# Seven past tiles of the first value unit moved beside the first forget unit; its own tile, queries and gate as units of their own

## The chip, the cores and the metric

The kernel runs on the 8 cores of one Trainium2 chip. Each core computes the same layer for another 128 of the 1024 tokens; no core talks to another. The time is that of the device, in microseconds, of the slowest core. Three runs of the kernel before gave 936.34, 937.36 and 938.38 us, a median of 937.36 us.

## What is computed

```python
D_MODEL, SEQ = 2048, 1024
mod = silu(c) @ w_ada + b_ada            # w_ada: 2048 x 6144
shift, scale, gate = split(mod, 3)
h = layernorm(x) * (1 + scale) + shift
rq, rk, rv, rg, hq, hf, hi, hg = split(h @ w_in)
ret = rmsnorm(retention(rotary(rq), rotary(rk), rv)) * silu(rg)      # 4 heads
f = lb + (1 - lb) * sigmoid(hf)                                      # 8 heads of 128
S_t = diag(f_t) S_(t-1) + (1 - f_t) hi_t^T ;  o_t = S_t^T hq_t
hgo = rmsnorm(o) * hg_norm_w * silu(hg)
y = concat(ret, hgo) @ w_out
x = layernorm(alpha * x + gate * y) * ln_w + ln_b
```

All is float32. Matrix products are made of three passes: each operand is split into a high part (rounded to float32r) and a low part (the rest), and high x high, high x low and low x high are added (PARTS in the code).

## The kernel before, in words

A core needs the state of all tokens before its own, so it holds h for eight tiles of 128 tokens: seven past tiles (NPRE) and its own, the last.

**Start.** x comes in eight tiles, is normalised, and turned on TensorE. w_ada's shift and scale columns come in 32 tiles of 1 MB (ada on SyncE, two transfers each), four to a block j of 256 channels, through four buffers (ABUFS). Of each tile VectorE multiplies and adds three of four row blocks (ada_add, ADA_DVE, L1405), and TensorE multiplies the fourth (mod_direct). mod_sums folds VectorE's sums over partitions, mod_columns (L1447, L1448) makes shift and scale of block j, ScalarE then modulates two of sixteen row groups of h and rounds them (L1048, L1050), and low_h (L1454) makes the low part. A buffer is loaded anew when VectorE (ada_used) and TensorE (ada_pe_used) are both done with it (L550).

**Units.** The input projection is cut in units of 8 steps; a step takes one slot of a ring of 8 slots (w_raw) for each column block of 256 columns and 256 rows of w_in. An "all" step multiplies all eight tiles (all_step), an "own" step the own tile alone (own_step, 6 matmuls of 256 columns). Units of before, in order: hf 0 (forget, all tiles, transposed: 24 matmuls of 512 columns a step), hq 0 (queries, own tile), hi 0 (values of all tiles, 48 matmuls of 256 columns, with the own tile's gate beside), then hf n with its queries and hi n with its gate for n = 1 to 3, then the retention units and the output projection. Each slot is rounded by ScalarE (w_hi, L1040), then its rest made by VectorE (w_lo, L1436), up to 7 slots ahead (AHEAD, splits_at). The gate columns of w_ada go through the same ring, one slot a step for 64 steps from hi 0 on, and VectorE adds them (gate_add).

**Unit 0.** It runs while w_ada arrives. Behind each of its four banks in step kp stands the direct multiplication of one w_ada tile of block kp + 2, and behind the step mod_sums(kp + 2). The last two steps have neither.

**Head pair n** has a chain over the engines: exponentials of the forget banks (forget_exps), logarithms (forget_logs, L1196 to L1199), keys (forget_keys, L1204 to L1216), scans on VectorE (running_decay, cumulate_logs), decayed keys on GpSimd (decay_keys), turned keys on TensorE (kturn, L869), levels, scores, state, output, mix. For pair 0 its first part lies beside the steps of hi 0, its second beside hf 1. The order on each engine is written out by hand (chains, SIDE_JOBS). In PSUM, `main` holds four banks for the "all" parts, `own` one, and sc0, sc1 and aux serve side jobs; w_ada's sums lie in sc0 and sc1.

## Time and profile before

| what | us |
|---|---|
| median of three runs | 937.36 |
| the profiled execution | 945.45 |
| its span, slowest core (7) | 943.6 |
| spans of the eight cores | 915.7 to 943.6 |
| TensorE busy, core 7 | 878.0 (93%) |
| VectorE busy | 538.3 (57%) |
| ScalarE busy | 378.1 (40%) |
| GpSimd busy | 159.1 (17%) |
| transferred | 147.20 MB, mean 156 GB/s |

PE is TensorE's matmul stream, PEld its weight loads, DVE VectorE, ACT ScalarE, POOL GpSimd, SP SyncE, which issues nearly all transfers. "PEclk" is the granted share of TensorE's full clock of 2.4 GHz; 0.50 is 1.2 GHz. Busy shares are averages over stages with different limits, so the rows below are taken by stage. Matmuls are pipelined: from the start of one to the start of the next is what it costs, and its own length is longer.

### The profile page before, as it was taken

Reading aid. Unit: us, or ns where it says so; the run is one execution under the profiler, and the core shown is the slowest. Engines: PE = TensorE matmul, PEld = TensorE weight load, DVE = VectorE, ACT = ScalarE, POOL = GpSimd, SP = SyncE. Lnnn points to the kernel's source line nnn. Section 1 sums busy time; section 2 is a strip of 40 time slices with the busy share of each in tenths; the row PEclk is TensorE's granted clock in tenths of the full one; section 3 lists DMA queues with packets and bytes.
Section 4 is the critical chain, followed back from the end, with each engine's and each line's share of the span. In section 5 each row is a group of like instructions: output and inputs, shape, how many; then the busy total and the mean of one; then the engine's idle time right before and its main releaser. Section 6 shows DMA issues by size and latency. Waiting matters only on the chain. (4 is left out here: it accounts for less than half of the span.)

```text
span 943.6 us, 13961 instructions; the slowest of 8 cores (915.7 to 943.6 us)
## 1 busy us (share of the span) xinstructions
PE 878.0 (93%) x5553; PEld 803.1 (85%) x5553; DVE 538.3 (57%) x890; ACT 378.1 (40%) x619; POOL 159.1 (17%) x186
## 2 busy tenths in 40 slices
PE   2648999999999999999999999999999999999994
PEld 2647878899988999889988899999999788878783
DVE  6857657446453364332734337454738657675787
ACT  3622332564222642246222463224434545443771
POOL 0000000002300032000500006062511622220250
PEclk9855687799999999999999999999998998999888
DMA  9988899153424343444333343335348254542891
GB/s 286 310 245 243 243 271 307 57 166 102 123 80 134 102 132 92 112 113 123 108 116 95 118 124 112 124 108 164 110 125 257 86 178 131 157 124 75 270 344 74
DMA packets 126961, 147.20 MB, mean 156 GB/s; under 512 B 7832, under 2 KB 104432, under 8 KB 125488
## 3 DMA queue, kind: packets, MB, share of 16 engines
q1 hardware_dynamic: 125664, 142.80, 50.6%
q0 software_dynamic: 512, 3.41, 0.9%
q8 instruction: 44, 0.72, 0.3%
q10 hardware_dynamic: 720, 0.10, 0.1%
q14 instruction: 21, 0.17, 0.1%
HBM read 145.23 MB, written 1.05 MB: 155 GB/s over the span
## 5 line engine op out<-in xcount | busy, mean ns | idle before, releaser
L1436 DVE TENSOR_TENSOR w_low<-w_raw,w_high 128x512 fp32r<-128x512 f32 x232 | 171.0, 764 | 212.4 <-ACT w_high L1040 212.1
L1040 ACT ACTIVATE w_high<-w_raw 128x512 fp32r<-128x512 f32 x238 | 146.2, 628 | 267.5 <-DMA w_raw<-w_in 260.5
L666 PE MATMUL main<-w_high,h_hi 128*128 128x256 f32 x768 | 220.8, 288 | 0.3 <-DVE v_buf L1494 0.3
L666 PE MATMUL main<-w_high,h_lo 128*128 128x256 f32 x768 | 219.0, 285 | 0.0
L666 PE MATMUL main<-w_low,h_hi 128*128 128x256 f32 x768 | 218.9, 285 | 0.0
L666 PEld LDWEIGHTS main<-w_high,h_hi 128*128 128x128 f32 x768 | 149.4, 195 | 0.5 <-issue 0.5
L666 PEld LDWEIGHTS main<-w_low,h_hi 128*128 128x128 f32 x768 | 149.5, 195 | 0.0
L666 PEld LDWEIGHTS main<-w_high,h_lo 128*128 128x128 f32 x768 | 149.4, 195 | 0.0
L666 PE MATMUL main<-h_hi,w_high 128*128 128x512 f32 x256 | 110.9, 433 | 0.3 <-DVE v_buf L1494 0.3
L666 PE MATMUL main<-h_hi,w_low 128*128 128x512 f32 x256 | 107.5, 420 | 0.0
L666 PE MATMUL main<-h_lo,w_high 128*128 128x512 f32 x256 | 107.1, 419 | 0.0
L1939 POOL COPY k_own<-g_k 128x128 f32<-128x128 f32 x8 | 4.4, 546 | 507.3 <-DVE g_s L1635 507.3
L1405 DVE SCALAR_TENSOR_TENSOR ada_sum<-ada_in,vecs,ada_sum 128x512 f32<-128x512 f32 x80 | 55.6, 747 | 33.8 <-DMA ada_in<-w_ada 33.8
L666 PEld LDWEIGHTS main<-h_hi,w_low 128*128 128x128 f32 x256 | 52.3, 204 | 12.1
L666 PEld LDWEIGHTS sc<-vecs,ada_in 128*128 128x128 f32 x256 | 47.7, 267 | 16.8 <-DMA ada_in<-w_ada 13.3
L666 PEld LDWEIGHTS main<-h_hi,w_high 128*128 128x128 f32 x256 | 52.4, 204 | 9.7 <-issue 0.5
L666 PEld LDWEIGHTS main<-h_lo,w_high 128*128 128x128 f32 x256 | 52.2, 204 | 9.3
L1048 ACT ACTIVATE lnx_t<-lnx_t,vecs 128x1024 f32<-128x1024 f32 x16 | 19.7, 1234 | 90.7 <-DVE vecs L1448 90.7
L666 PE MATMUL own<-w_high,h_hi 128*128 128x256 f32 x192 | 54.7, 285 | 1.1 <-DVE w_low L1436 1.1
L666 PE MATMUL sc<-vecs,ada_in 128*128 128x1 f32 x256 | 43.7, 294 | 12.2 <-DMA ada_in<-w_ada 12.2
L666 PE MATMUL own<-w_low,h_hi 128*128 128x256 f32 x192 | 54.6, 285 | 0.0
L666 PE MATMUL own<-w_high,h_lo 128*128 128x256 f32 x192 | 54.6, 284 | 0.0
(306 smaller groups left out, 1581.5 us busy)
## 6 DMA issues: line engine op xcount, KB each, us to landing
w_raw<-w_in SPq DMA_DIRECT2D x216, 256.0 KB, 3.5
ada_in<-w_ada SPq DMA_DIRECT2D x64, 512.0 KB, 7.7
w_raw<-w_ada SPq DMA_DIRECT2D x64, 256.0 KB, 3.0
x_in<-x SPq DMA_DIRECT2D x8, 1024.0 KB, 17.0
ew_raw<-w_out SPq DMA_DIRECT2D x30, 256.0 KB, 6.8
x_raw<-x SPq DMA_DIRECT2D x16, 448.0 KB, 3.9
w_raw<-w_out SPq DMA_DIRECT2D x22, 256.0 KB, 7.9
xw_raw<-w_out SPq DMA_DIRECT2D x6, 256.0 KB, 6.9
```

The source lines that it names most:

```text
L666: return nc.tensor.matmul(*a, skip_group_check=True, **k)
L1040: fn(high_of(step), raw_of(step), ACT.Copy).then_inc(w_hi_ready, 1)
L1048: fn(lnx_t[:, k, :], lnx_t[:, k, :], ACT.Identity, bias=shift_t[:, k:k + 1], scale=scale1_t[:, k:k + 1])
L1405: stt(out=acc, in0=w, scalar=c_k, in1=acc, op0=ALU.mult, op1=ALU.add).then_inc(ada_used, 1)
L1436: tt(low_of(step), raw_of(step), high_of(step).bitcast(F32), ALU.subtract).then_inc(w_lo_ready["dve"], 1)
L1939: nc.gpsimd.tensor_copy(k_own[:, cc * P:(cc + 1) * P], g_k[:, cc, OWN])
```

## The change

A new kind of step, "early", is put behind each "all" step of unit 0: it multiplies the seven past tiles by the first value columns and accumulates them in the banks own, sc0, sc1 (two tiles each) and aux (one). w_ada's sums move to aux, 32 columns behind that tile. The unit hi 0 is gone; in its place come hv 0 (values, own tile) and hg 0 (gate, own tile) after hq 0, each of 8 steps with 6 matmuls. VectorE copies the four banks out (read_early) ahead of its work in hq 0.

Other parts that go with it: the loads of the ring stand two by two behind each block of w_ada (16 in the start instead of 12). Of the first eight w_ada tiles TensorE multiplies two row blocks, later one of every second tile (ON_PE), and all of it after both wide parts of a step. mod_direct and mod_sums of block j wait for mod_ready. The chain of head pair 0 moves: exponentials, logarithms and keys into hq 0 (steps 0, 2, 5), scans into hv 0 (step 4), the rest into hf 1, its mix into hi 1. The gate columns start in hf 1, two a step there. k_dec of pair 0 has a place of its own. Pairs 1 to 3, the retention part and the output stay.

```diff
-ADA_DVE = 3
...
 UNIT.append(("hq", 0, None, C_HQ))
-UNIT.append(("hi", 0, C_HI, C_HG))
+UNIT.append(("hv", 0, None, C_HI))
+UNIT.append(("hg", 0, None, C_HG))
...
-GATE_UNIT, GATE_BLOCKS = UNIT_NO["hi", 0], D // 512
+SECOND_HALF = (("hv", 0), ("rg", 0), ("rg", 1), ("rg", RET_HEADS - 1))
+
+
+GATE_UNIT, GATE_BLOCKS = UNIT_NO["hf", 1], D // 512
...
+        if _u == 0:
+            RING_STEPS.append(("early", 0, _kp))
...
+        if GATE_UNIT <= _u <= UNIT_NO["rk", 0]:
+            _first = sum(len(gates) for gates in GATE_AT.values())
+            GATE_AT[_u, _kp] = [_first + g for g in range(2 if _u == GATE_UNIT else 1)]
+            RING_STEPS += [("gate", 0, g) for g in GATE_AT[_u, _kp]]
...
-START_SPLITS = STEPS + 2
-START_LOADS = 4
+START_SPLITS = 2 * STEPS + 2
+
+ON_PE = {i: (2, 3) if i < 8 else (3,) if i % 2 else () for i in range(32)}
+ON_DVE = {i: [kk for kk in range(4) if kk not in ON_PE[i]] for i in range(32)}
+DVE_BY = {i: sum(len(ON_DVE[j]) for j in range(i + 1)) for i in range(32)}
+PE_BY = {i: sum(len(ON_PE[j]) > 0 for j in range(i + 1)) for i in range(32)}
...
+for _u, _step, _jobs in (
+        (0, 0, ("qturn", "kturn0", "kturn1")), (0, 1, ("kturn2", "kturn3")),
+        (0, 4, ("scores0",)), (0, 5, ("scores1", "hg_state")), (0, 6, ("hg_o",)), (1, 1, ("mix",))):
+    for _job in _jobs:
...
-                sp.wait_ge(ada_used, ADA_DVE * (i - ABUFS + 1))
-                sp.wait_ge(ada_pe_used, i - ABUFS + 1)
+                sp.wait_ge(ada_used, DVE_BY[i - ABUFS])
+                sp.wait_ge(ada_pe_used, PE_BY[i - ABUFS])
...
-        for i in range(4):
-            ada(i)
-        sp.dma_start(masks[:], masks_dram).then_inc(tables_in, 16)
-        for step in RING_STEPS[:RING]:
-            ring_load(step)
-        for i in range(4, 8):
-            ada(i)
-        issued = RING
-        for j in range(2, NK // 2):
+        for j in range(NK // 2):
             for i in range(4 * j, 4 * j + 4):
                 ada(i)
-            if j >= START_LOADS:
-
-                ring_load(RING_STEPS[issued])
-                issued += 1
-        for step in RING_STEPS[issued:]:
+            if j == 0:
+                sp.dma_start(masks[:], masks_dram).then_inc(tables_in, 16)
+            for step in RING_STEPS[2 * j:2 * j + 2]:
+                ring_load(step)
+        for step in RING_STEPS[NK:]:
...
-            if part == 0:
-                if j >= 2:
-                    pe.wait_ge(mod_ready, j - 1)
-                elif j == 0:
-                    pe.wait_ge(smalls_placed, 1)
-                    pe.wait_ge(cond_ready, 1)
+            if not ON_PE[i]:
+                return
+            if i == 0:
+                pe.wait_ge(smalls_placed, 1)
+                pe.wait_ge(cond_ready, 1)
+            if j:
+                pe.wait_ge(mod_ready, j)
...
-            for kk in range(ADA_DVE, 4):
+            for kk in ON_PE[i]:
...
-            pe.wait_ge(ada_used, 4 * ADA_DVE * (j + 1))
-            for i in range(4):
+            pe.wait_ge(ada_used, DVE_BY[4 * j + 3])
+            if j:
+                pe.wait_ge(mod_ready, j)
...
-                if u == 0 and kp < STEPS - 2:
-                    mod_direct(kp + 2, b)
+
+        def early_step(kp):
+
+            step = ("early", 0, kp)
+            slot, _ = ring_slot(step)
+            wait_lo(pe, step)
+            for b, bank in enumerate((own, sc0, sc1, aux)):
+                if b == 0 and kp == 0:
+                    pe.wait_ge(smalls_placed, 1)
+                elif b == 3:
+                    pe.wait_ge(mod_ready, min(kp + 2, NK // 2))
+                for ti in range(2 if b < 3 else 1):
+                    t = 2 * b + ti
+                    for kk in range(2):
+                        k = 2 * kp + kk
+                        for i, (hp, wp) in enumerate(PARTS):
+                            last = mm(bank[:, ti * W:(ti + 1) * W], h_part[hp][:, k, t * P:(t + 1) * P],
+                                      w_part[wp][:, slot, kk * W:(kk + 1) * W],
+                                      start=(k == 0 and i == 0 and ti == 0 and b < 3), stop=(k == NK - 1 and i == 2))
+                if kp == STEPS - 1:
+                    last.then_inc(early_done, 1)
+                elif b == 3:
+                    last.then_inc(w_used, 1)
...
+                pe.wait_ge(early_read, 1)
...
+                if u == 0:
+                    early_step(kp)
                 if own_col is not None:
                     own_step("own", u, kp)
                 if u in ALSO:
                     own_step("also", u, kp)
                 if u == 0 and kp < STEPS - 2:
+                    for part in range(4):
+                        mod_direct(kp + 2, part)
...
-            for step in RING_STEPS[0:2] if j == 0 else RING_STEPS[j + 1:j + 2]:
+            for step in RING_STEPS[2 * j:2 * j + 2]:
...
+                elif n == 2:
+                    forget_logs(0)
+                elif n == 5:
+                    forget_keys(0)
+            elif kind == "hg":
+                if n == 0:
+                    read_own(("hq", 0), q_raw[:])
+                    read_own(("hv", 0), v_buf[:, NPRE, :])
+            elif (kind, i) == ("hf", 1):
+                if n == 0:
+                    read_own(("hg", 0), g_raw[:])
+                elif n == 1:
+                    copy_hq(0)
+                    level_exps(0)
+                elif n >= 4:
+                    hi_chain(0, n - 4)
...
-                if i == 4 * j + 1:
+                if i == 4 * j:
                     mod_columns(j - 1)
-                    split_lo(RING_STEPS[0:2] if j == 1 else RING_STEPS[j:j + 1])
-            low_h(j - 1)
+                elif i == 4 * j + 2:
+                    low_h(j - 1)
+                    split_lo(RING_STEPS[2 * j - 2:2 * j])
...
+        def read_early():
+            for b, bank in enumerate((own, sc0, sc1, aux)):
+                tiles = 2 if b < 3 else 1
+                dve.wait_ge(early_done, b + 1)
+                nc.vector.tensor_copy(v_buf[:, 2 * b:2 * b + tiles, :],
+                                      bank[:, 0:tiles * W].rearrange("p (t n) -> p t n", t=tiles)).then_inc(early_read, 1)
...
+            if kind == "hq":
+                if n == 0:
+                    read_early()
+            elif kind == "hv":
+                if n == 4:
+                    running_decay(0)
+                    cumulate_logs(0)
+            elif (kind, i) == ("hf", 1):
+                if n == 0:
+                    level_args(0)
+                elif n == 1:
+                    copy_keys(0, 0)
+                    copy_keys(0, 1)
+                elif n == 2:
+                    copy_keys(0, 2)
+                    copy_keys(0, 3)
...
-            if (u, n) in GATE_AT:
-                gate_add(GATE_AT[u, n])
+            for gate in GATE_AT.get((u, n), ()):
+                gate_add(gate)
...
-            if kind == "hi":
+            if kind in ("hq", "hi"):
```

## Rows read from the trace of the kernel before

**Rows 1.** Spans and granted clock of cores 2 and 7.

```profile
core 2: 915.7 us, clock 0.953
core 7: 943.6 us, clock 0.917
```

**Rows 2.** Windows of core 7, cut at the borders of units (columns: first line).

```profile
core 7: us, PE busy (x) PEld busy (x) DVE busy (x) ACT busy (x) POOL busy (x), PEclk, DMA share, GB/s
79.05:188.77 109.72, 106.80 (x481) 93.12 (x482) 67.11 (x107) 38.33 (x41) 0.00 (x0) 0.71 0.74 221
188.77:195.84 7.07, 6.01 (x49) 5.80 (x48) 4.91 (x8) 5.35 (x10) 0.00 (x0) 1.00 0.65 199
195.84:250.48 54.64, 54.35 (x451) 54.18 (x449) 29.74 (x50) 25.82 (x34) 14.76 (x21) 0.98 0.43 119
```

**Rows 3.** Windows of core 7: one step of unit 0, and its last two.

```profile
97.49:114.75 17.26, 17.26 (x75) 15.17 (x74) 10.32 (x17) 5.01 (x5) 0.00 (x0) 0.60 0.77 231
...
176.17:188.77 12.60, 12.60 (x50) 10.24 (x50) 3.98 (x7) 8.27 (x11) 0.00 (x0) 0.86 0.08 22
```

**Rows 4.** Timeline of TensorE, core 7: the value unit.

```profile
195.84 0.28 PE L666 MATMUL main<-w_high,h_hi 128*128 128x256 f32 x1
...
201.60 0.28 PE L666 MATMUL own<-w_high,h_hi 128*128 128x256 f32 x1
...
235.55 0.93 PE L869 MATMUL sc<-ident,k_dec 128*128 128x128 f32 x7
```

**Rows 5.** Tile ada_in, core 7, 40 to 180 us: from issue to landing.

```profile
DMA to landing us min/median/max: 4.5/7.5/13.0
```

**Rows 6.** Timeline of TensorE, core 7, at half clock (start, length, what).

```profile
75.62 3.57 PE L666 MATMUL sc<-ones,ada_sum 128*128 128x1 f32 x16 [0.24 <-DVE ada_sum L1405]
79.05 0.77 PE L666 MATMUL main<-h_hi,w_high 128*128 128x512 f32 x1
...
81.76 1.70 PE L666 MATMUL sc<-vecs,ada_in 128*128 128x1 f32 x8
```

**Rows 7.** Timeline of TensorE, core 7, at full clock.

```profile
128.63 1.93 PE L666 MATMUL sc<-ones,ada_sum 128*128 128x1 f32 x16
130.42 0.48 PE L666 MATMUL main<-h_hi,w_high 128*128 128x512 f32 x1
...
131.89 0.95 PE L666 MATMUL sc<-vecs,ada_in 128*128 128x1 f32 x8
```

**Rows 8.** Windows of 1 us, core 7: busy TensorE, granted clock, transfers.

```profile
160.00:161.00 1.00, 1.00 (x6) 0.84 (x4) 0.00 (x0) 0.00 (x0) 0.00 (x0) 0.55 1.09 349
...
181.00:182.00 1.00, 1.00 (x6) 0.80 (x6) 0.74 (x1) 0.75 (x2) 0.00 (x0) 1.00 0.00 0
```

**Rows 9.** Page, part 2: GB/s moved in 40 slices of 23.6 us.

```profile
GB/s 286 310 245 243 243 271 307 57 166 102 123 80 134 102 132 92 112 113 123 108 116 95 118 124 112 124 108 164 110 125 257 86 178 131 157 124 75 270 344 74
```

**Rows 10.** Timeline of VectorE, core 7.

```profile
73.49 2.08 DVE L1405 SCALAR_TENSOR_TENSOR ada_sum<-ada_in,vecs,ada_sum 128x512 f32<-128x512 f32 x3 [2.40 <-DMA ada_in<-w_ada]
75.49 2.35 DVE L1454 TENSOR_TENSOR h_lo<-lnx_t,h_hi 128x1024 fp32r<-128x1024 f32 x2
...
190.68 4.91 DVE L1436 TENSOR_TENSOR w_low<-w_raw,w_high 128x512 fp32r<-128x512 f32 x8 [7.49 <-ACT w_high L1040]
...
221.87 3.93 DVE L1635 TENSOR_TENSOR_SCAN g_s<-g_s,ones 128x896 f32<-128x896 f32 x2
```

**Rows 11.** Timeline of TensorE, core 2: first matmul behind unit 0.

```profile
173.93 0.28 PE L666 MATMUL own<-w_high,h_hi 128*128 128x256 f32 x1
```

**Rows 12.** Timeline of ScalarE, core 7, value unit before (chain of head pair 0).

```profile
207.25 2.01 ACT L1196 ACTIVATE g_s<-g_s,ones 128x2048 f32<-128x2048 f32 x1
...
213.03 1.13 ACT L1040 ACTIVATE w_high<-w_raw 128x512 fp32r<-128x512 f32 x2
214.07 2.18 ACT L1204 ACTIVATE g_k<-g_k,vecs 128x1024 f32<-128x1024 f32 x2
...
219.26 1.31 ACT L1040 ACTIVATE w_high<-w_raw 128x512 fp32r<-128x512 f32 x2
```

More of the change, by code:

```diff
@@ L107 @@
             RING_STEPS.append(("also", _u, _kp))
-        if _u >= GATE_UNIT and _all is not None and len(GATE_AT) < GATE_STEPS:
-            GATE_AT[_u, _kp] = len(GATE_AT)
-            RING_STEPS.append(("gate", 0, GATE_AT[_u, _kp]))
-assert len(GATE_AT) == GATE_STEPS
+        if GATE_UNIT <= _u <= UNIT_NO["rk", 0]:
+            _first = sum(len(gates) for gates in GATE_AT.values())
+            GATE_AT[_u, _kp] = [_first + g for g in range(2 if _u == GATE_UNIT else 1)]
+            RING_STEPS += [("gate", 0, g) for g in GATE_AT[_u, _kp]]
+assert sum(len(gates) for gates in GATE_AT.values()) == GATE_STEPS
 LATE_OWN = [("own", LAST_OWN, _kp) for _kp in range(STEPS)]
 LATE_IN_G = 2
-GATE_SUM_AT = {at: n // NK for at, n in GATE_AT.items() if n % NK == NK - 1}
+GATE_SUM_AT = {at: gates[-1] // NK for at, gates in GATE_AT.items() if gates[-1] % NK == NK - 1}
 K_ORDER = list(range(NK // 2, NK)) + list(range(NK // 2))
@@ L183 @@
     if _kind != "gate":
-        _ends_bank = _kind == "out" and OUT_ORDER[_n][0] == K_ORDER[-1] or _kind in ("all", "own", "also") and _n == STEPS - 1
+        _ends_bank = (_kind == "out" and OUT_ORDER[_n][0] == K_ORDER[-1]
+                      or _kind in ("all", "early", "own", "also") and _n == STEPS - 1)
         USED_NO[_step] = None if _ends_bank or _kind in ("wa", "wb") else 1 + sum(v is not None for v in USED_NO.values())
@@ L368, in hymba_layer, with k_dec_of @@
     assert r_at <= A0 + NK * P * 2
-    k_dec, _ = place("k_dec", at, [P, 2, PRE])
+    k_dec_first, k_at = place("k_dec_first", A0, [P, 2, PRE])
+    assert k_at <= at
+    k_dec_later, _ = place("k_dec_later", at, [P, 2, PRE])
+    def k_dec_of(n):
+        return k_dec_later if n else k_dec_first
     mix_hi, _ = place("mix_hi", at, [P, NK, P], F32R)
@@ L591, in ring_load @@
                     sp.wait_ge(bank_done[OUT_ORDER[b_n][1]], ALL_NO[LAST_K] + 1)
-            if kind in ("all", "own", "also"):
-                col = ALSO[u] if kind == "also" else UNIT[u][2 if kind == "all" else 3]
+            if kind in ("all", "early", "own", "also"):
+                col = C_HI if kind == "early" else ALSO[u] if kind == "also" else UNIT[u][2 if kind == "all" else 3]
                 dst, src = raw_of(step).rearrange("p (k n) -> p k n", k=2), w_in_k[:, 2 * n:2 * n + 2, col:col + W]
@@ L868, in kturn @@
             for i, t in enumerate(range(4 * (part % 2), min(4 * (part % 2) + 4, NPRE))):
-                last = nc.tensor.transpose(bank[:, i * P:(i + 1) * P], k_dec[:, part // 2, t * P:(t + 1) * P], ident[:])
+                last = nc.tensor.transpose(bank[:, i * P:(i + 1) * P], k_dec_of(n)[:, part // 2, t * P:(t + 1) * P], ident[:])
             last.then_inc(filled[name], 1)
@@ L887, in hg_state @@
         def hg_state(n):
-            for b in range(4):
-                pe.wait_ge(bank_read[b], ALL_NO[UNIT_NO["hi", n]])
+            if n:
+                for b in range(4):
+                    pe.wait_ge(bank_read[b], ALL_NO[UNIT_NO["hi", n]])
+            else:
+                pe.wait_ge(early_read, 4)
+                pe.wait_ge(own_read, OWN_NO["hv", 0])
             wait_emptied(pe, "kturn2", n)
@@ L928, in side @@
                     pe.wait_ge(emptied[bank], SIDE_NO[job, i, bank] - 1)
+                else:
+                    pe.wait_ge(early_read, 4)
             JOBS[job](i)
@@ L1050, in _ @@
                 fn(h_hi[:, k, :], lnx_t[:, k, :], ACT.Copy).then_inc(h_made, 1)
-        w_hi(RING_STEPS[START_SPLITS - 1])
+        for step in RING_STEPS[NK:START_SPLITS]:
+            w_hi(step)
         act.wait_ge(h_ready, NK)
@@ L1395, in ada_add @@
                 dve.wait_ge(mod_done, i // 4 - 1)
[L1396 to L1400 removed]
+            first = DVE_BY[4 * (i // 4) - 1] if i >= 4 else 0
+            for n, kk in enumerate(ON_DVE[i]):
+                w, c_k = ada_in[i % ABUFS][:, kk, :], cond[:, 4 * (i % 4) + kk:4 * (i % 4) + kk + 1]
+                no = (DVE_BY[i - 1] if i else 0) + n
+                acc = ada_sum[(i // 4) % 2][(no - first) % 2][:]
+                if no - first < 2:
                     ts(acc, w, c_k, None, ALU.mult).then_inc(ada_used, 1)
@@ L1444, in mod_columns @@
             dve.wait_ge(mod_done, j + 1)
-            sums = (sc0, sc1)[j % 2]
+            sums = aux[:, W + 4 * j:W + 4 * j + 4]
             js = slice(2 * j, 2 * j + 2)
```

46 lines of the change are left out of this document (26 added, 20 removed).

## The prediction

> **What bounds the kernel now.** Time as a whole: the profiled execution took 945.45 us, its slowest core 943.6 us [rows 1]; the median of the runs shown is 937.36 us, so the profiled one is 8.1 us above it. I read first the spans of the cores, then windows of the slowest core cut at the borders of the units, then single instructions. From 195.84 us on TensorE hardly rests (54.35 of 54.64 us busy, at a granted clock of 0.98 [rows 2]), so work taken out of there is time gained. Unit 0, the first forget unit, is another matter: it holds 8 steps of 24 matmuls of 512 columns, and takes from 79.05 to 188.77 us, 109.7 us at a mean clock of 0.71, with the DMA engines 74% busy at 221 GB/s [rows 2]. Its last two steps, without w_ada sums between them, take 12.60 us at a clock of 0.86 [rows 3]: 10.8 us at full clock, 5.4 us a step. The six that feed w_ada take up to 17.26 us, at 0.60 [rows 3]. So the stage is not short of useful TensorE work; it is slow, since it waits for w_ada and runs at 1.2 GHz much of the time. That is room for other work, and the change puts seven tiles of the first value unit there.
>
> **What leaves the busy part.** The value unit's step is 48 matmuls of 256 columns: 195.84 to 201.60 us, 5.76 us or 0.12 us each [rows 4]. Seven tiles of eight are 42 of them, 5.04 us a step, 40.3 us over eight steps. They are not simply deleted: they return in unit 0, and what stays (own tile of queries, values, gate: 6 matmuls, 0.72 us a step) becomes three short units in a row.
>
> **Start of unit 0.** For the first eight w_ada tiles TensorE now multiplies two of four row blocks instead of one. A group of 8 records takes 1.70 us at half clock [rows 6], so 16 take some 3.3 us. Six of the eight early weight loads no longer stand ahead of the fifth w_ada tile. It can go when its buffer is free at some 47 us and lands by 53 to 55 us (landing takes 4.5 to 13 us, median 7.5 [rows 5]). The sums of block 0 end near 58 us, then four direct groups of 3.3 us (13.1) and the sums (3.57 us at half clock [rows 6]) give 74.5 us for the first wide matmul instead of 79.05: minus 4.5 us. The cover (w_ada lands earlier) gone, this is 0.
>
> **A step of unit 0 after the change.** At full clock TensorE needs 5.4 for the forget part, 5.0 for the value part, 1.9 for two direct groups (0.95 each) and 1.8 for the sums (128.63 to 130.42 us) [rows 7]: 14.1 us. All at half clock it is 10.8 + 9.0 + 3.4 + 3.6 = 26.8 us (10.8 is four times the 2.71 us from 79.05 to 81.76 us [rows 6]; 9.0 is 42 times 256 columns at 1.2 GHz, with the ratio of the 512-column ones). Which clock? The rows show it fall behind a block of narrow matmuls (0.55 at 160 us, right after sums) and return after unbroken wide ones (1.00 at 181 us, after 5 us of nothing else) [rows 8]. Today each 2.7 us of wide work is followed by 1.6 us of narrow work. Afterwards 10.4 us stand together and 3.7 us of narrow work stand together: it will fall once and return once a step. I take 5 to 7 us at half clock, 3.2 us lost: 17.3 us.
>
> The other loop is that of the w_ada buffers. Direct multiplication used to stand between banks; now all of a block's direct groups come after both wide parts, so buffers 1 and 3 come free once a step, together. Call that moment 0. Tile 1 of the next block lands at 6.5 us (between the least, 4.5, and the median, 7.5 [rows 5]), the next two 3.5 us apart: 10 and 13.5. (1.05 MB at the 310 GB/s of the page's second slice is 3.4 us, at the 245 of its third 4.3 [rows 9]; I take the lower, since the slices of 243 hold pauses in which TensorE held the buffers.) VectorE then adds 3 blocks (2.08 us [rows 10]) by 8.6, 4 blocks (2.7) by 12.7, does two h_lo (2.35 [rows 10]) and two splits (0.61 each, 8 in 4.91 us [rows 10]) by 16.3, and the last 3 by 18.3. The sums wait for that. TensorE meets the sums one step later, so with period P the wait is 18.3 - P, and P = 17.3 + 18.3 - P, or 17.8 us. VectorE's own work in it is 12.6 us and hides. The wait of the aux bank's early matmuls for mod_ready falls due some 9 us into a step, when it was met 6 us before: nothing. The second early load a step is 0.26 MB, in the 3.5 us slack before the next block's tile 0.
>
> First period 16.9 (no wait yet), five of 17.8, then two steps without w_ada: 10.4 + 3.3 for the clock, and 10.4. Together 130 us: unit 0 ends at 204.6 instead of 188.77, **plus 15.8 us on core 7**. The steps after the change are set by loops that are alike on every core, so I give all cores this end; core 2, whose unit 0 ends at 173.93 [rows 11], would be 30.7 us later there.
>
> **From unit 0 to the second forget unit.** Today 188.77 to 250.48: 61.7 us [rows 2]. After: three units of 8 x 0.72 = 17.3 us of TensorE, but ScalarE and VectorE come short. Set 0 at the end of unit 0. The exponentials of the forget banks start while the value part still runs and are done by 0. TensorE has eight loaded slots. ScalarE must then split weights at 0.53 each and, by its written order, do the forget logarithms behind the query unit's third step (207.25 to 213.03, 5.8 us [rows 12]) and the keys behind the sixth (214.07 to 219.26, 5.2 us [rows 12]). Before, each lay beside 6.5 us of TensorE work, here beside 0.72. Slot 23 comes free only at 0, lands at 3.2, so ScalarE starts the logarithms at 5.8, ends 11.6; three splits; keys to 18.3. TensorE stands still from 7.2 to 12.8 and from 15 to 19.6, ends the value unit at 21.7. The gate unit waits for two reads that ScalarE makes after its split of slot 38 (landing 24.6): 26.0. VectorE's two scans (3.93 us [rows 10]) and 0.8 more hold slot 36 until 29. At half clock for its first half after these rests the gate unit ends at 34.5. So 61.7 becomes 34.5: **minus 27.2**. The side jobs of head pair 0 that stood in the value unit move into the second forget unit, where TensorE has no rest to hide them: 14 key transposes (two groups of 7, the row of one shows 0.93 us with its tail [rows 4], some 0.8 without) and two of the queries (0.3) are **plus 1.9**. Their other ends keep three steps of distance, and GpSimd's key products, released by the scans at 28 us, are ready at 35, before the second forget unit's first step is over. Gate columns of w_ada now take 2 loads a step in that unit: 1.05 MB in 6.2 us, 170 GB/s, below the rates of the rows [rows 9]: nothing.
>
> **Sum.** Core 7 of this execution: +15.8 - 27.2 + 1.9 = -9.5, so 936 instead of 945.45. But part of core 7's lag is its slow clock in unit 0, which the change evens out: core 2, 915.7 us [rows 1], loses 30.7 - 25.3 = 5.4 us by the same sum, to 921, and is still not last. The core that ends last in a run at the median lies between; for it I take unit 0 to end at 184, +20.6 - 25.3 = -4.7. 937.36 - 4.7 = **932.7 us**.
>
> The clock fell after the sums (0.55 at 160 us [rows 8]). A rule of the Trainium skill speaks against this change ("TensorE: Matmul & The Clock Gate", HAM oscillation): matmul work that is cut by waits for a transfer re-enters the slow clock at every tile and pays each time. The trace agrees by that 0.55. Without such a fall the step would be (14.1 + 18.3) / 2 = 16.2 us and the time 925; with it, it is the 17.8 above.
>
> **Rivals.** (a) Forecast, 45%: 928 to 937. (b) The cheap case, 25%: the clock is back after 3 us and rings land early, P 16.4 (minus 7), or the three short units need 31 (minus 3): 924. For it: the wide block is three times as long as today's. (c) The slower case, 20%: the buffer loop. Direct multiplication stands behind both wide parts, so buffers 1 and 3 stay shut all that time, and the transfers pause once the open ones are full. If a tile of 1.05 MB takes 4.3 us, as at 245 GB/s [rows 9], 4.5 tiles' worth a step are 19.4 us of transfer, with some pause 20: 2.2 more in five periods, +11 from there, 944 us. It decides from P = 18.7 on (the gain of 4.7 is gone), and is slower by a measurable amount from 19.1. Against it: in the slow slices TensorE held buffers back. (d) 8%: P near 18.7, no gain: 937. (e) 2%: the clock never comes back inside a step, P 26.8, +45, 978 us; against it the row of 181 us [rows 8].
>
> **How the numbers follow.** 0.2% or 1.9 us is about what can be told from no change. (b) and 35 of the 45 points of (a) are faster: 0.60. Ten points of (a) and (d) are the same: 0.18. (c) and (e): 0.22. Range: P from 16.2 (minus 8) to 19.4 (plus 8) and the section from 31 to 38 (minus 3.5 to plus 3.5), not both at their ends: 921 to 943.
>
> **What would show it.** First wide matmul at 74 to 76 us; steps of unit 0 17 to 18.5 us apart; unit 0 over at 200 to 208 on all cores, closer together than the 174 to 189 of now; TensorE idle twice in the three short units, behind ScalarE's L1196 group and L1204 group; second forget unit at 236 to 242 on core 7. Wrong if the clock in unit 0 stays near 0.6, if DMA share in it is above 0.95 with steps of 20 us, or if the three short units take under 28 or over 40 us.

## The result, and the profile after

The changed kernel takes 950.87 us (median of four runs, 947.96 to 966.95); the kernel before, on the same chip, 937.87 us (median of four). The ratio is 1.0123, with an interval of 1.007 to 1.0176. (In some executions of any of these kernels one die or both show a lower granted clock; the ratios leave those out, so that a median over all runs can lie elsewhere, and of `e_buf5`, all of whose six executions were of this kind, cores 4 to 7 alone are used.) The forecast was 932.7 us, range 921 to 943, with slower at 0.22. It was wrong in its sign, and the time lies outside its range.

The first view is that of the cores (span, mean granted clock), of the changed kernel; it answers to [rows 1]:

```profile
core 2: 934.4 us, clock 0.928
core 3: 950.5 us, clock 0.916
...
core 7: 924.8 us, clock 0.943
```

The profiled execution took 952.26 us. Core 7, the slowest before (943.6), is now among the fastest; core 3 ends last, and core 2 has gone from 915.7 to 934.4. The mean of the eight spans goes from 928.7 to 935.8 us, +7.1. Between the two profiled executions (945.45 and 952.26) the difference is 6.8 us; between the medians it is 13, since the profiled execution of before lay 8 us above its median. I explain the 7.1 us, which both traces show core by core. More executions say the same of the mean and add the spread: over 21 executions of the kernel before, the mean of the eight cores is 928.1 us and the slowest core's time lies 9.7 us above it; over three of the changed kernel these are 936.4 and 13.5 us. So some 8 us are paid by every core, and some 4 by a slowest core that lies further from the mean.

The second view is windows cut at the borders of the units, as in [rows 2]: unit 0 with its value part, then the three short units, on core 7, and the same two on core 3.

```profile
core 7: us, PE busy (x) PEld busy (x) DVE busy (x) ACT busy (x) POOL busy (x), PEclk, DMA share, GB/s
75.95:201.80 125.85, 121.84 (x722) 110.40 (x722) 80.62 (x128) 47.03 (x55) 0.00 (x0) 0.87 0.72 220
...
201.80:236.70 34.90, 23.97 (x146) 23.20 (x145) 23.70 (x30) 22.14 (x30) 6.94 (x6) 0.71 0.53 161
```

```profile
core 3: us, PE busy (x) PEld busy (x) DVE busy (x) ACT busy (x) POOL busy (x), PEclk, DMA share, GB/s
78.57:217.80 139.23, 130.66 (x721) 118.33 (x722) 80.77 (x128) 47.09 (x55) 0.00 (x0) 0.80 0.66 198
217.80:253.60 35.80, 23.87 (x146) 22.90 (x145) 23.18 (x30) 22.03 (x30) 6.92 (x6) 0.71 0.52 156
```

The short units take 35 to 36 us on both: that saving is there. Unit 0 is what differs: 125.9 us on core 7, 139.2 on core 3. On core 3 TensorE stands idle for 8.6 of them, has the lower clock (0.80), and the DMA engines move less (share 0.66, 198 GB/s). All three are worse together, and the bytes are the same on both cores, so a lower rate may be only the longer time; which is the cause and which the result the experiments have to tell.

Means over the eight cores, each read from the timeline of TensorE (first wide matmul; first matmul of the own bank behind unit 0's value part; first of the second forget unit; end of the span):

| | before | after | difference |
|---|---|---|---|
| first wide matmul | 76.5 | 77.6 | +1.1 |
| end of unit 0 (with value part) | 181.35 | 210.8 | +29.4 |
| second forget unit begins | 242.4 | 246.2 | +3.8 |
| from there to the end | 686.3 | 689.6 | +3.3 |
| span | 928.7 | 935.8 | +7.1 |

So 29.4 us were paid in unit 0, 25.6 got back in the short units, and 3.3 paid behind them; the forecast had 20.6, 27.2 and 1.9.

**Where a step loses its time.** These are waits of core 3: first the DMA queue's own (60 to 200 us), then VectorE's and TensorE's (78 to 195 us), of the kernel after (total, times, longest).

```profile
SPq L570 <- PE aux L680: 34.4, 7, 9.5
```

```profile
DVE ada_sum L1474 <- DMA ada_in<-w_ada: 26.7, 11, 6.4
...
PE aux L680 <- DVE ada_sum L1474: 8.4, 2, 4.2
```

Line 570 is the wait of `ada(i)` for TensorE's direct multiplication. In the kernel before the same wait of core 3 is this:

```profile
SPq L550 <- PE sc L666: 51.2, 19, 4.0
```

Its total was larger before, but it came 19 times and never lasted over 4.0 us; now it comes seven times and lasts up to 9.5. (The kernel before also has longer waits of the queue for slots of the ring, up to 11.3 us on core 3; they come at 161 us and later, when its last w_ada tile has been issued.) Behind a long wait for TensorE the transfers stop, VectorE waits for them (26.7 us), and TensorE waits for VectorE (8.4 us in two waits). One such step, from the timeline of TensorE on core 3 (start, length):

```profile
131.66 2.18 PE L680 MATMUL aux<-vecs,ada_in 128*128 128x1 f32 x16
133.69 3.21 PE L680 MATMUL aux<-ones,ada_sum 128*128 128x1 f32 x16
...
150.96 1.02 PE L680 MATMUL aux<-vecs,ada_in 128*128 128x1 f32 x8 [0.17 <-DMA ada_in<-w_ada]
156.17 2.08 PE L680 MATMUL aux<-ones,ada_sum 128*128 128x1 f32 x9 [4.19 <-DVE ada_sum L1474]
```

Windows of 2 us and the timeline of VectorE show what came between:

```profile
132.00:134.00 2.00, 2.00 (x17) 2.00 (x17) 1.32 (x3) 0.00 (x0) 0.00 (x0) 0.81 0.01 2
134.00:136.00 2.00, 2.00 (x12) 2.00 (x12) 0.89 (x2) 0.00 (x0) 0.00 (x0) 0.54 0.17 26
136.00:138.00 2.00, 2.00 (x8) 1.81 (x8) 0.23 (x2) 0.80 (x1) 0.00 (x0) 0.50 0.82 203
...
154.00:156.00 2.00, 0.00 (x0) 0.00 (x0) 2.00 (x4) 0.00 (x0) 0.00 (x0) 0.69 0.97 268
```

```profile
143.59 2.08 DVE L1474 SCALAR_TENSOR_TENSOR ada_sum<-ada_in,vecs,ada_sum 128x512 f32<-128x512 f32 x3 [6.43 <-DMA ada_in<-w_ada]
147.92 2.74 DVE L1474 SCALAR_TENSOR_TENSOR ada_sum<-ada_in,vecs,ada_sum 128x512 f32<-128x512 f32 x4 [2.25 <-DMA ada_in<-w_ada]
150.57 2.35 DVE L1523 TENSOR_TENSOR h_lo<-lnx_t,h_hi 128x1024 fp32r<-128x1024 f32 x2
152.84 1.29 DVE L1505 TENSOR_TENSOR w_low<-w_raw,w_high 128x512 fp32r<-128x512 f32 x2
154.05 2.07 DVE L1474 SCALAR_TENSOR_TENSOR ada_sum<-ada_in,vecs,ada_sum 128x512 f32<-128x512 f32 x3
```

The direct block ends at 133.8 us. Just then the DMA engines stand still (share 0.01, 2 GB/s): every open buffer is full, the rest are behind TensorE. Traffic is above 200 GB/s only in the window from 136. SP issues the two halves of tile 1 at 132.8 and 133.3 us, as soon as the first eight direct records are done, and those of tile 2 from 133.9 us on; the second half of tile 1 lands behind the first half of tile 2 (143.6 and 143.3 us). So tile 1 is there 9.8 us after the end of the block, tile 2 14.1 us after it, and VectorE is done at 156.1, 22.3 us after it. The prediction had 6.5, 10 and 18.3 for these three. VectorE's pieces between are as long as they were priced (2.08, 2.74, 2.35, 1.29, 2.07); the landings are late.

A table of the steps of unit 0 (six distances of the sums, mean of eight cores, from the timeline of TensorE; "waiting" is the gaps inside, "working" the rest; "wide at half clock" is the time in 512- and 256-column matmuls that show the longer length, with some 0.3 us of doubt where lengths lie between the two; the last column is of the first five of the six distances) serves for all that follows:

| kernel | step | waiting | working | wide at half clock | sums | DMA share, GB/s |
|---|---|---|---|---|---|---|
| before | 15.62 | 0.56 | 15.06 | 5.1 | 2.34 | 0.94, 281 |
| b_late | 16.77 | 1.35 | 15.42 | 4.5 | 3.31 | 0.82, 244 |
| after | 18.58 | 1.13 | 17.45 | 4.3 | 2.83 | 0.83, 247 |
| e_between | 16.80 | 0.86 | 15.94 | 2.8 | 2.25 | 0.95, 282 |
| e_noearly | 17.21 | 3.07 | 14.14 | 4.1 | 3.24 | 0.89, 265 |
| e_nodirect | 16.57 | 1.52 | 15.05 | 2.8 | 2.49 | 0.97, 287 |

The windows of core 3 behind the last column, for before, after, b_late and e_between:

```profile
72.55:156.50 83.95, 81.73 (x360) 71.92 (x360) 53.81 (x86) 25.04 (x25) 0.00 (x0) 0.66 0.91 260
75.15:174.42 99.27, 90.70 (x492) 82.49 (x492) 65.25 (x104) 28.75 (x30) 0.00 (x0) 0.77 0.78 231
72.67:158.78 86.11, 76.97 (x361) 68.56 (x361) 53.81 (x86) 25.05 (x25) 0.00 (x0) 0.70 0.80 234
74.64:159.82 85.18, 80.82 (x492) 73.72 (x493) 61.74 (x97) 28.81 (x30) 0.00 (x0) 0.88 0.95 279
```

In these steps the DMA engines of the kernel before are busy 94% of the time. The 74% that the forecast started from is a mean over unit 0 with its last two steps, which load next to nothing.

### The profile page after: what moved, and what is told of

It reads as the page before. It is cut to its first block and busy times, and to the rows that moved or that the text cites. A ratio compares the mean times of both kernels' runs of the same rounds, so it can differ in the third digit from the quotient of the medians.

```text
span 950.5 us, 13944 instructions; the slowest of 8 cores (924.1 to 950.5 us)
## 1 busy us (share of the span) xinstructions
PE 878.2 (92%) x5521; PEld 805.2 (85%) x5521; DVE 551.7 (58%) x904; ACT 381.7 (40%) x626; POOL 162.0 (17%) x186
## 5 line engine op out<-in xcount | busy, mean ns | idle before, releaser
L680 PE MATMUL main<-w_high,h_hi 128*128 128x256 f32 x640 | 183.9, 287 | 0.0
L680 PE MATMUL main<-w_low,h_hi 128*128 128x256 f32 x640 | 182.2, 285 | 0.0
L680 PE MATMUL main<-w_high,h_lo 128*128 128x256 f32 x640 | 182.2, 285 | 0.0
L680 PEld LDWEIGHTS main<-w_high,h_hi 128*128 128x128 f32 x640 | 124.1, 194 | 0.0
L680 PEld LDWEIGHTS main<-w_low,h_hi 128*128 128x128 f32 x640 | 124.0, 194 | 0.0
L680 PEld LDWEIGHTS main<-w_high,h_lo 128*128 128x128 f32 x640 | 124.0, 194 | 0.0
L680 PE MATMUL own<-w_high,h_hi 128*128 128x256 f32 x240 | 70.9, 295 | 11.9 <-DVE w_low L1505 7.9
L680 PEld LDWEIGHTS own<-w_high,h_hi 128*128 128x128 f32 x240 | 48.6, 203 | 14.2 <-DVE w_low L1505 8.7
L680 PEld LDWEIGHTS own<-w_low,h_hi 128*128 128x128 f32 x240 | 48.7, 203 | 1.3
L680 PEld LDWEIGHTS own<-w_high,h_lo 128*128 128x128 f32 x240 | 48.7, 203 | 0.0
```

Source lines behind the costliest of these rows:

```text
L680: return nc.tensor.matmul(*a, skip_group_check=True, **k)
```

## The experiments

Theory 1: unit 0's step is longer than forecast since the w_ada buffers come free late and together, behind both wide parts; what follows is a wait, and a clock that falls with it. Rivals: the value part is simply too much work for TensorE (Theory 2 in the expectations); eight cores asking at once cannot get w_ada sooner (Theory 3); the later chain of head pair 0 is what costs; the start is.

**Do the direct groups cost by where they stand?** `e_between` puts one part ahead of the value part and one behind its second bank:

```
 in the loop, ahead of early_step(kp):    mod_direct(kp + 2, 1)
 in early_step, behind bank b == 1:       mod_direct(kp + 2, 3)
 in the loop, ahead of mod_sums: -        for part in range(4): mod_direct(kp + 2, part)
```

> The changed kernel with the direct multiplication put back among the wide matmuls: that of tile 1 behind the forget part, that of tile 3 in the middle of the value part, instead of both behind the step. Theory 1: buffers 1 and 3 are freed 8 and 4 us sooner, a step falls from 18.6 to 17.3 us in the mean, the kernel to about 941 us. Theory 2: narrow work cuts the wide block in three, the clock returns later, a step stays at 18.6 or grows to 19.5. Theory 3: 18.6.

Measured: ratio 0.9945 (0.9906 to 0.9984), median 933.78 us. The same work in another order, and the kernel is faster than before instead of slower, by more than Theory 1 had said (941 us). The step falls by 1.78 us, to 16.80 for an expected 17.3; the second forget unit begins at 233.4 instead of 246.2. The queue's wait on core 3:

```profile
SPq L570 <- PE aux L680: 19.6, 10, 4.1
```

Its longest is 4.1 us again. Of the 1.78 us only 0.27 are waiting; 1.5 are the same work at a higher clock (0.89 for 0.79 in the mean of the cores). The DMA engines are now busy 95% of the time: a step carries 4.8 MB at 282 GB/s, and with no pause at all the same would take some 16 us (an estimate, 0.95 of the 16.9 us of these steps). With the pauses gone the transfers are close to being what limits this stage. Core 6 shows what can be had, in a window over five steps of `e_between`:

```profile
86.50:157.00 70.50, 67.03 (x457) 61.59 (x456) 55.02 (x90) 27.55 (x28) 0.00 (x0) 1.00 0.99 304
```

There the clock never falls and the transfers never pause (share 0.99, 304 GB/s). In the changed kernel core 6 has a clock of 0.78 and 235 GB/s over about the same steps:

```profile
89.00:170.00 81.00, 75.17 (x422) 68.67 (x421) 54.73 (x88) 23.00 (x24) 0.00 (x0) 0.78 0.78 235
```

**Does the order alone cost in the kernel before too?** `b_late` is the kernel before, with its direct groups moved behind the fourth bank and nothing else changed.

```
 in all_step:            -  if u == 0 and kp < STEPS - 2: mod_direct(kp + 2, b)
 ahead of mod_sums(kp + 2): +  for part in range(4): mod_direct(kp + 2, part)
```

> The kernel before (no value part in unit 0), with one edit: the direct multiplication of the next w_ada block stands behind all four banks of a step instead of one row block behind each bank. Theory 1 (the step of unit 0 is set by when TensorE frees the w_ada buffers): the buffer whose block used to be multiplied behind the first bank comes free some 8 us later in the step, so the distance of two sums in unit 0 grows from the 15.6 us (mean of the cores) of the kernel before to 17 us or a little more; the second forget unit begins some 8 us later and the time is near 944 us. Theory 2 (the step is set by TensorE's work and its clock; where the direct groups stand does not matter): 15.6 us and 937 us, within 0.2 % of the kernel before. A third reading, that longer unbroken wide work keeps the clock up, would give less than 15.6 us.

Measured: ratio 1.0104 (1.0057 to 1.0151), step 16.77 instead of 15.62 us, second forget unit at 253.5 instead of 242.4. The step grew as Theory 1 said, 0.2 us short of the 17 it named; the second forget unit is 11 us later, for an expected 8. Its wait on core 3:

```profile
SPq L550 <- PE sc L666: 22.1, 7, 10.1
```

Seven waits of up to 10.1 us, the same pattern as in the changed kernel, without a value part anywhere. Of the 1.15 us a step 0.79 are waiting and 0.36 clock. So the late place alone costs the kernel 1%, with no value work in it, and the share of the DMA engines falls from 0.94 to 0.82. That the value work by itself explains the loss is ruled out by this run and `e_between` together.

**Does one more buffer help?** `e_buf5` changes `ABUFS = 4` to 5, VectorE's four sums tiles going to a place where x lay.

> The changed kernel with a fifth buffer for w_ada (the four sums of VectorE move into rows 12 and 14 of h_hi, where x lay). In the changed kernel a step of unit 0 takes 17.5 to 19.5 us by core, 18.6 us in the mean of eight cores, and the second forget unit starts at 246.2 us in the mean. Theory 1 (buffers 1 and 3 stay shut while both wide parts run, transfers pause, TensorE then waits for late tiles): a fifth buffer lets one more tile in during the wide parts, a step falls to 17.3 us in the mean and the slowest core to 17.8; second forget unit at 239; the kernel near 940 us. Theory 2 (TensorE itself bounds the step: more work and half clock behind the narrow block): a step stays at 18.6, no change. Theory 3 (the chip cannot deliver w_ada faster with eight cores asking): a step stays at 18.6 with the DMA engines busy over 95%.

There is no ratio. On cores 4 to 7 the step falls from 18.17 to 17.15 us, waiting from 0.85 to 0.26, working from 17.32 to 16.89. A buffer more takes away most of the waiting, as it should if buffers are what is short, but little of the clock's part. Theory 1 had said 17.3 us, from this kind of relief. What it does to the time was not settled.

**Is it the value work?** `e_noearly` leaves the value part's matmuls out in the six middle steps but for one per bank:

```
 for kk in range(2 if kp in (0, STEPS - 1) else 1): ...   if i and kp not in (0, STEPS - 1): continue   (and one ti)
```

> The changed kernel with the value part of unit 0 left out but for its first and last step (in the six between one matmul a bank stays; the first value unit's results are left out). Transfers, splits and waits are all there. It tells what the 5 us of value part cost in a step of 18.6 us. If TensorE bounds the step (theory 2): 4 to 6 us less, 13 to 14 us. If the buffer loop bounds it (theory 1): the moment at which the buffers open comes 5 us sooner after the last opening, the step falls to VectorE's and the transfers' share of the loop, 15.5 to 16.5 us. If delivery bounds it (theory 3): 18 us stay.

Ratio 0.9998 (0.996 to 1.0035). With most of the value work gone the step is still 17.21 us, 3.07 of them waiting, where the kernel before needs 15.62. No theory had this: Theory 1 said 15.5 to 16.5, Theory 2 13 to 14, Theory 3 that 18 stay. TensorE's work is not what sets it. The DMA engines are busy 0.89 of these steps, more than in the changed kernel (0.83), so part of the 17.2 is what the transfers take by themselves: 4.6 MB, or 16 us at the 287 GB/s of `e_nodirect`. This run doesn't separate that part from the late release.

The length of the loop follows from the prediction's own relation. A step and the wait in it are together the time from a release to the sums that need it: 17.21 + 3.07 = 20.3 us here, 18.58 + 1.13 = 19.7 in the changed kernel, 17.7 in `e_between`, 18.1 in `b_late`, 16.2 before. The prediction had 18.3 for the changed kernel. These sums are estimates, since not every gap is of that wait, but they agree that the late place costs some 2 us of loop, in both kernels.

**Is it TensorE's share of w_ada?** `e_nodirect` gives TensorE no block of w_ada behind the eighth tile, so that VectorE does all four:

```
-ON_PE = {i: (2, 3) if i < 8 else (3,) if i % 2 else () for i in range(32)}
+ON_PE = {i: (2, 3) if i < 8 else () for i in range(32)}
```

> The changed kernel without direct multiplication from the ninth w_ada tile on: VectorE adds all four row blocks of each tile (16 a block instead of 14, 1.3 us more), TensorE only folds the sums, and no buffer waits for TensorE. Theory 1: the buffers come free as VectorE reads them, a step is bound by TensorE (17.3 less 1.9 for the direct groups) and falls to 15.5 to 16.5 us; the kernel near 935 us. Theory 2: it falls by the 1.9 to 3.4 us of the groups, to 15.5 to 16.5 as well, but TensorE is busy all the time before and after. Theory 3: it stays at 18 or more. That VectorE becomes the bound (14 us of work a step) would show in a wait of the sums for it, at 17 us a step.

Ratio 0.9986 (0.9948 to 1.0023), step 16.57 us, just above the 15.5 to 16.5 that Theory 1 and Theory 2 both named. So this run doesn't tell the two apart: TensorE's work falls by 2.4 us, of which 1.9 are the direct groups at full clock. It does show the transfers without a pause (share 0.97), and it speaks against Theory 3, which had 18 us or more. `e_between` does too.

**The start.** `e_start3` gives TensorE one block instead of two for the first eight tiles: `(3,) if i < 8 or i % 2 else ()`.

> The changed kernel with one row block in four on TensorE for the first eight w_ada tiles too, as it was before the change (VectorE adds three). The first wide matmul was forecast at 74.5 us and came at 77.6 in the mean of eight cores (76.5 in the kernel before). If the doubled direct multiplication at half clock holds the start (14 us for the second block on TensorE), the first wide matmul comes at 73 to 74 us and everything behind is 3 to 4 us earlier; if the arrival of w_ada holds it, 77.6 stays.

The first wide matmul comes at 74.8 instead of 77.6 us, the step stays at 18.25. Ratio 1.0079 (1.0031 to 1.0127). So the doubled direct blocks cost the start 2.8 us. They aren't why the kernel is slow: without them it still lies above the kernel before.

**The chain of head pair 0.** Two kernels. `e_sliver` cuts ScalarE's logarithms and keys of pair 0 to 32 columns; `e_chain` moves the whole chain later (logarithms behind the gate unit's last split, keys into the second forget unit, side jobs from its step 3 on).

> The changed kernel with the forget logarithms and keys of head pair 0 cut to 32 columns a head on ScalarE (the pair's forget values are left out: its first exponentials are of zero). This prices what ScalarE's chain costs in the three short units. In the changed kernel these take 35.4 us in the mean of eight cores (end of the value part to the second forget unit), for 17.3 us of TensorE work. If ScalarE's written order holds TensorE (theory of the prediction): 9 to 10 us less, 25 to 26 us, the two rests behind the logarithms (5.5 us) and the keys gone. If the eight slots of the ring and their transfers hold it: at most 3 us less.

> The changed kernel with head pair 0's chain later, everything computed: logarithms behind the last step of the gate unit, keys in step 0 of the second forget unit, scans in step 1, turned queries and keys in steps 3 and 4, scores in 6 and 7, output and mix in the value unit behind. Units and unit 0 stay. If ScalarE's order is what holds the three short units: 35.4 falls to 22 to 26 us, nothing comes back later, the kernel 9 to 12 us faster than the changed one, near 940 us. If the chain's place was needed: the time comes back as waits in the second forget unit or the value unit behind, and the kernel stays at 948 to 951.

Short units: 27.8 us and 26.8 us instead of 35.45, somewhat above the 25 to 26 and 22 to 26 expected. So ScalarE's logarithms and keys do hold TensorE, by some 8 us. But the times are 1.014 (1.0053 to 1.0227) and 1.0101 (1.0036 to 1.0167): not told apart from the changed kernel's 1.0123. In `e_chain` the second forget unit takes 66.0 us from its first matmul to the next bank's exponentials, against 59.8 in the changed kernel, and TensorE waits in it for the gate read on core 3:

```profile
PE own L680 <- ACT g_raw L1133: 4.7, 1, 4.7
```

So 6.2 of the 8.6 us that the short units save are paid there, as the second half of the expectation had it.

**Together.** `e_pair` is `e_between` with `e_start3`; `e_combo` adds `e_chain`; `e_combo2` puts the logarithms behind the gate read instead of ahead of it.

> The changed kernel with two edits: direct multiplication of the next block between the banks again (one part ahead of the value part, one behind its second bank), and one row block instead of two multiplied directly for the first eight w_ada tiles. Theory 1: the first wide matmul comes at 75 us (2.8 us sooner than in the changed kernel, as the edit of the start alone gave), the distance of sums is 16.8 us as with the first edit alone, so unit 0 ends some 1.7 us sooner than with the first edit alone and the time is 931 to 933 us, 0.9925 of the kernel before. Rival (the start is taken back by the buffers, which then are not yet loaded): 933.8 us as with the first edit alone.

> Three edits of the changed kernel at once: direct multiplication among the wide matmuls (measured alone 933.78 us), one row block in four on TensorE at the start (first wide matmul 2.8 us earlier alone), and the later chain of head pair 0. If the three are separate terms: a step of unit 0 16.8 us, first wide matmul 75, short units 22 to 26 us, together 933.8 - 2.5 - 10 = 921 us, a ratio of 0.982 to the kernel before. If the steps of unit 0 are longer again with the start earlier, or the short units are held by the ring: 926 to 930.

> Direct multiplication between the banks, the smaller direct part at the start, and the chain of head pair 0 (logarithms, keys, scans, side jobs) moved into the second forget unit, with the logarithms behind ScalarE's read of the gate bank and not ahead of it. In the version with the logarithms ahead of that read TensorE waited 4.7 us for it on one bank of the second forget unit. Theory A (what the later chain gained in the short units was given back by that one wait): TensorE's wait for the gate read falls below 1 us, the second forget unit takes some 63 us instead of 67.6, and the time is 928 us, 0.989 of the kernel before. Theory B (head pair 0's serial chain has a fixed length and only its place changes): the wait moves to another line of the second forget unit, the unit still takes 66 to 68 us, and the time is 931 us.

| | ratio | step | second forget unit begins | and takes | mean span |
|---|---|---|---|---|---|
| e_between | 0.9945 (0.9906 to 0.9984) | 16.80 | 233.4 | 59.7 | 922.9 |
| e_pair | 0.9896 (0.9824 to 0.9968) | 16.90 | 234.2 | 58.9 | 924.1 |
| e_combo | 0.9921 (0.9875 to 0.9967) | 16.80 | 225.1 | 67.6 | 923.4 |
| e_combo2 | 0.9916 (0.9862 to 0.997) | 16.83 | 227.7 | 64.9 | 922.8 |

All four beat the kernel before by 0.5 to 1%, and their intervals overlap. The start of `e_pair` is sooner (75.3 against 76.6 us), its second forget unit is not (234.2 and 233.4): the start's gain is lost inside unit 0, as the rival had it for this kernel. The DMA engines are busy 97% of its steps, so a sooner start finds the transfers no sooner; that this is the reason was not tested. `e_combo` misses the 0.982 (921 us) of three separate terms. In `e_combo2` the wait for the gate read is gone, and another has come, on core 3:

```profile
PE main L680 <- DVE w_low L1506: 3.7, 1, 3.7
...
PE sc L911 <- DVE k_tok L1731: 0.7, 1, 0.7
```

VectorE's weight split stands behind the chain's work there. The unit's 64.9 us lie between Theory A's 63 and Theory B's 66; the wait that moved to another line is B's. Pair 0's chain has to be done somewhere, and moving it is worth nothing measurable.

## Why the prediction was wrong

**What failed: the buffer loop of a step.** "With period P the wait is 18.3 - P, and P = 17.3 + 18.3 - P, or 17.8 us." TensorE's own part was right: 17.45 us measured for 17.3. The loop was mis-sized: 19.7 us in the changed kernel, for 18.3. The wrong terms are the landings behind the release. I took tile 1 at 6.5 us and the next 3.5 us later, as if the transfers started at once; in the step shown they land 9.8 and 14.1 us after it. VectorE's part behind tile 2's landing, 8.2 us there, is what was forecast (8.3), so the landings are the whole excess of that loop. When both buffers open together, the engines have drained (2 GB/s at the release), and tile 1 shares them with what SP issues behind it. The step is 18.58 us: six of them are 5.6 us more than the forecast's 105.9. The late place itself, which the forecast took as given, is what costs: `e_between` does the same work in 16.80 us. The second early load of a step was put at nothing as well, "in the 3.5 us slack"; it is 0.26 MB, some 0.9 us at 282 GB/s, in a stage whose DMA engines were already 94% busy. No run takes it out alone, but it may be part of why even `e_between` needs 1.2 us a step more than the kernel before.

**And that all cores would be alike.** "The steps after the change are set by loops that are alike on every core, so I give all cores this end", 204.6 us. Cores 5 and 7 are there (204.7 and 201.8), the other six are at 207.6 to 217.8. The spread, 16 us, is as wide as the 15 us of before. The long waits (over 2.5 us) came in nine of the forty inner steps, two of them on core 3 and none on core 7. They cost twice: the step behind one needs 18.1 us of work, the others 17.0, with the sums at 3.44 us instead of 2.51. The forecast had a wait of 0.5 us in every step; in truth it is none in most and 4 in some. Its own relation allows for that: the next wait is the loop less this step, so a step without a wait is followed by one with a long wait. On core 0 the waits of the six steps are 0, 5.3, 0, 7.0, 0 and 0.1 us; the forecast took the mean of the two for every step. The two cores that end last, 3 and 0, had two long waits each, and the two that end first, 5 and 7, none; but core 2 had two as well and lies in the middle, so that the wider spread (13.5 us between mean and slowest core, for 9.7) comes from them is likely and not shown.

**The start.** Forecast 74.5 us, measured 77.6 (mean), 75.95 on core 7, against 76.5 and 79.05 before. On core 7 the gain is 3.1 of the 4.5 us. On core 3 the sums of block 0 end at 60.2 us instead of 58, and the direct records of block 1 take 13.95 instead of 13.1 us. The mean core gained nothing: it had been 2.5 us better than core 7, from which I reckoned.

**The last steps** went better: 210.8 is 6.2 us above 204.6, while the start (3.1) and the six periods (5.6) add up to 8.7; so the last two steps, with the sums ahead of them, took 2.5 us less than forecast.

**The short units** were right: 35.45 us (mean) for 34.5. The stalls on core 7 behind ScalarE's logarithms and keys, and of the gate unit:

```profile
214.64 0.58 PE L680 MATMUL own<-w_high,h_hi 128*128 128x256 f32 x1 [5.49 <-DVE w_low L1505]
...
221.28 0.58 PE L680 MATMUL own<-w_high,h_hi 128*128 128x256 f32 x1 [2.43 <-DVE w_low L1505]
...
228.50 0.55 PE L680 MATMUL own<-w_high,h_hi 128*128 128x256 f32 x1 [3.01 <-ACT v_buf L1133]
```

From 201.8 the first ends at 12.8 us, as forecast (7.2 to 12.8); the second ends at 19.5 (19.6) but is 2.4 us long instead of 4.6; the third ends at 26.7 (26.0). The logarithms on ScalarE of core 7:

```profile
207.47 2.01 ACT L1247 ACTIVATE g_s<-g_s,ones 128x2048 f32<-128x2048 f32 x1
```

**The side jobs** were put at 1.9 us; what comes behind the second forget unit's start is 3.3 us longer. That excess of 1.4 was not looked into further.

**The sum.** The mean core gets +29.4 - 25.6 + 3.3 = +7.1 us. The forecast had +20.6 - 27.2 + 1.9 = -4.7. Of the 11.8 us between them 8.8 are unit 0 (6.2 by its end, 2.65 because I reckoned from an end at 184 us where the mean core had 181.35), 1.6 the short units (0.95 by their length, the rest by what they replaced: 61.05 us in the mean for 61.7), and 1.4 the work behind. Some 4 of the further 6 us between 932.7 and 950.87 are the slowest core, which lies further above the mean than before (13.5 for 9.7 us).

**The rivals.** (c) had the mechanism and the sign: buffers 1 and 3 shut behind both wide parts, transfers that pause, decided from a step of 18.7 us, slower from 19.1. It was given 20% and 944 us. Its argument was the transfer rate (245 GB/s in the mean), with a step of 20 us; the changed kernel's 247 GB/s is largely a result of the pauses, since the kernels without them move 281 to 287 GB/s in the same steps. The kernel was slower already at a step of 18.58 us, below the 18.7 from which (c) was to decide, for the start, the mean core's earlier end of unit 0 before, and the spread came on top. Against it I had held that "in the slow slices TensorE held buffers back". That was true, and it was a reason for (c), because the change makes TensorE hold them longer.

**The clock.** The table shows another time at half clock with another order of narrow and wide work: 4.3 us of wide work a step in the changed kernel, 2.8 in `e_between`, with the same instructions. The forecast's total for it held, but a fixed loss behind each narrow block is not how it goes: with 8 records at a place, core 6 did not lose it from its second step on. The rule that the prediction named, from the Trainium skill ("TensorE: Matmul & The Clock Gate", HAM oscillation), is that matmul work cut by waits for a transfer re-enters the slow clock each time. The trace agrees by the 3.44 us of sums behind the nine long waits, against 2.51 elsewhere. The 0.55 at 160 us, which the prediction put beside the rule, is another thing: TensorE was busy in every window of 1 us from 150 to 161, at a clock of 1.00 up to 160, and what stood ahead of the fall was narrow work, a direct block and the sums (156.3 to 158.9 us), then 1 us of wide matmuls, and no wait. How much of the 1.5 us comes from fewer waits and how much from shorter narrow blocks stays open; `e_buf5`, where waiting falls and the groups stay in place, gives 0.4 of them.

## What to carry to other kernels

Work put into a stage that waits for a stream must not stand between the stream's buffers and their release: put the small consumer between the new blocks, as `e_between` does (ahead of them all was not tried). Look at the longest single wait of the DMA queue for a buffer of that stream, and at the DMA share in the steps that stream, not at the total: 51 us in 19 waits of at most 4 left the DMA engines of core 3 busy 91% of the time, 34 us in seven of up to 9.5 left them at 78%. When a loop of transfer and compute is priced, the first landing behind a release is priced with an idle queue before it and the next transfers beside it, and the answer is taken for the mean core and the worst core, since a wait that comes now and then isn't one shared evenly.

## What the runs showed of the chip

The granted clock differs with the order of the same instructions: 42 matmuls of 256 columns and 24 of 512 a step, with 16 narrow direct records in one block, ran at 0.78 on core 6 (89 to 170 us); with the 16 in two blocks of 8, at 1.00 (86.5 to 157 us), although each step still held 16 narrow records of sums. The waits and the pauses of the transfers changed with the order, so that the length of the narrow blocks is the cause is not shown. A fall without any wait stands in the kernel before (0.55 at 160 us, core 7).

A core's transfer rate, with eight cores asking at once, was 231 GB/s in the changed kernel and 279 in `e_between` on core 3, over the same five steps; core 6 of `e_between` reached 304 GB/s at a DMA share of 0.99. The edit between them changes only where the direct groups stand, and with that how long the buffers are held.
